# The shift of the modulated norms moved to GpSimd, the evictions of the output projections gathered on ScalarE

## What was changed

GpSimd gets riders of its own: it runs `modulate` (the shift) for all norms but those of the input, in its one program, which also issues the weight loads of the SwiGLU. In the SwiGLU it ticks five times behind each weight load from the fourth hidden chunk on (15 times, and all the ticks of the output projection, behind the third). ScalarE loses these shifts and takes the odd chunks of the output projections' evictions, which VectorE did. In the key projections GpSimd ticks at the head and the end of each block, and waits for its last shift ahead of its own memsets and of one of its multiplications.

```diff
@@ pe_prog, wout @@
-                    b = bk.take(("wo", l, gt, nch), wod if nch % 2 else wov, (l, gt, nch))
+                    b = bk.take(("wo", l, gt, nch), wov, (l, gt, nch))
@@ pe_prog, ffn @@
-                        pe.wait_ge(*nh.at((h_key(l, 1, gt), 7)))
+                        pe.wait_ge(*nhp.at((h_key(l, 1, gt), 7)))
@@ act_prog, norm @@
             rstd(no, 1)
-            for c in range(8):
-                yield from k.till("mod", c)
-                modulate(no, c)
@@ act_prog, wout @@
                 for nch in range(8):
-                    if nch % 2:
-                        side.tick()
-                        continue
                     act.wait_ge(*wom.at((l, gt, nch)))
@@ dve_prog, pre @@
-            pre_hist.append((nhd if by_dve else nh, (key, c)))
+            pre_hist.append((nhd if by_dve else nh if sub_layer is None else nhp, (key, c)))
@@ dve_prog, wout @@
                 for nch in range(8):
-                    if nch % 2:
-                        dve.wait_ge(*wom.at((l, gt, nch)))
-                        p = ps[bk.of[("wo", l, gt, nch)]][:, :n]
-                        o = out_chunk((l, 0), nch, grp, lt, n)
-                        if bias is None:
-                            dve.tensor_copy(o, p).then_inc(*wod.inc((l, gt, nch)))
-                        else:
-                            dve.tensor_scalar(o, p, cv(bias, nch), None, ALU.add).then_inc(*wod.inc((l, gt, nch)))
                     if n == 512 or nch % 2:
                         side.tick()
@@ pool_prog @@
+        side = Riders()
+
+        def norm(no, plan):
+            key, sub_layer, (l, s), (gt, grp, lt, n, v) = jobs[no]
+            k = Clock(plan)
+            for c in range(8):
+                yield from k.till("mod", c)
+                pool.wait_ge(*nt.at((key, c)))
+                pool.tensor_scalar(HB[grp][:, c, lt:lt + n], ntmp[c % 4][:, :n], 1.0, B_(l, s, c, v), ALU.mult, ALU.add
+                                   ).then_inc(*nhp.inc((key, c)))
+                last_mod.append((key, c))
+
+        def own_done():
+
+            pool.wait_ge(*nhp.at(last_mod[-1]))
+
+        def wout(l):
+            for (gt, grp, lt, n, v) in ATT_BLOCKS:
+                side.push(norm(job_no[((l, 0), gt)], NORM_AT[gt]), 0)
+                side.tick(8 if n == 512 else 4)
@@ pool_prog, ffn @@
                             pool.dma_start(out=awb1[ng % 4][:], in_=ada_w_d[1, ng]).then_inc(*aw1_ld[ng % 4].inc(ng, 16))
+                    if gi == 0 and hc == 2:
+                        wout(l)
+                        side.tick(15)
+                    elif gi or hc > 2:
+                        side.tick(5)
                 for nch in range(8):
                     if len(d_hist) >= 2:
                         pool.wait_ge(*dnm.at(d_hist[-2]))
                     s = len(d_hist) % 2
                     pool.dma_start(out=wdb[s][:], in_=wdn_d[l, nch]).then_inc(*wdn_ld[s].inc((l, gi, nch), 16))
                     d_hist.append((l, nch, lastb))
+                    side.tick(len(blocks))
+                for i, (gt, lt, n, v) in enumerate(blocks):
+                    if l == 0:
+                        side.push(norm(job_no[((l, 1), gt)], out_plan(l, gi, i)), 0)
@@ pool_prog, key projections @@
+            if bi == 3:
+                side.drain()
+            side.tick(10)
...
+                own_done()
                 pool.tensor_tensor(krf[64:96, :n], krf[64:96, :n], rk[2][64:96, :n], ALU.mult).then_inc(*kp.inc(("r", gt)))
...
+            side.tick(4)
```

More of the change, by code:

```diff
@@ L474, in build_pass @@
     nhd = sig("norm_modulated_dve")
+    nhp = sig("norm_modulated_pool")
     ntp = sig("out_scaled")
@@ L499, in build_pass @@
     wom = sig("wout_summed")
-    wov = sig("wout_evacuated_even")
-    wod = sig("wout_evacuated_odd")
+    wov = sig("wout_evacuated")
     wgu_ld = [sig("gate_up_w_loaded%d" % i) for i in range(3)]
@@ L883, in pe_prog @@
                 side.drain()
-            pe.wait_ge(*nh.at((h_key(1, 0, gt), 7)))
+            pe.wait_ge(*nhp.at((h_key(1, 0, gt), 7)))
             h = QM[grp]
@@ L1127, in norm @@
                 if s == 0:
-                    act.wait_ge(*wov.at((l, gt, 2 * i)))
-                    act.wait_ge(*wod.at((l, gt, 2 * i + 1)))
+                    act.wait_ge(*wov.at((l, gt, 2 * i + 1)))
                 elif i == 0:
@@ L1160, in wout @@
                         act.activation(o, p, AF.Identity, bias=cv(bias, nch), scale=1.0).then_inc(*wov.inc((l, gt, nch)))
-                    if n == 512:
+                    if n == 512 or nch % 2:
                         side.tick()
@@ L1851, in pool_prog @@
         last_q = []
+        last_mod = []
+        side = Riders()
[14 more added lines that the diff above has]
+                side.tick(8 if n == 512 else 4)
         def rope_rows(pool, bi):
@@ L1944, in pool_prog @@
         pool.memset(VG[:, :, 64:128], 1.0).then_inc(*vm1.inc("VG"))
+        pool.wait_ge(*vm1.at("VG"))
         for g in range(2):
@@ L1965, in pool_prog @@
                 pool.wait_ge(*kp.at(("k", gt)))
+                own_done()
                 pool.tensor_tensor(krf[64:96, :n], krf[64:96, :n], rk[2][64:96, :n], ALU.mult).then_inc(*kp.inc(("r", gt)))
+                pool.wait_ge(*kp.at(("r", gt)))
             pool.wait_ge(*kd.at(("kdone", gt)))
```

## The computation

```python
D_MODEL = 1024
DEPTH = 2
FFN_HIDDEN = 2816

def _modulate(h, shift, scale):
    return h * (1.0 + scale[:, None, :]) + shift[:, None, :]

def _swiglu(h, wg, wu, wd):
    return (jax.nn.silu(h @ wg) * (h @ wu)) @ wd
...
    for l in range(DEPTH):
        ...
        hs = _modulate(_rmsnorm(xs, norm_pre[l, 0]), ms[:, 0], ms[:, 1])
        ...
        xs = xs + ms[:, 2][:, None, :] * _rmsnorm(os_, norm_post[l, 0])
        fs = _modulate(_rmsnorm(xs, norm_pre[l, 1]), ms[:, 3], ms[:, 4])
        xs = xs + ms[:, 5][:, None, :] * _rmsnorm(_swiglu(fs, ffn_w_gate[l], ffn_w_up[l], ffn_w_down[l]), norm_post[l, 1])
```

## The kernel as it stood

| | before |
|---|---|
| time, median of 3 runs | 2766.79 us (2761.39 to 2841.47) |
| the profiled execution, time | 2756.74 us |
| its span, slowest core | 2755.2 us |
| TensorE busy | 2407.9 us (87%) |
| ScalarE busy | 1337.5 us (49%) |
| VectorE busy | 1143.1 us (41%) |
| GpSimd busy | 178.8 us (6%) |
| chain that ended last | TensorE 72%, VectorE 8%, ScalarE 7%, issue 5%, DMA 5%, GpSimd 1% |

### Profiler output for the unedited kernel

The page is one execution under the profiler, slowest core; times in us unless marked ns, Lnnn a source line. Parts: engine busy times, 40 slices in busy tenths (PEclk is TensorE's granted clock), DMA queues, the critical chain, the costliest instruction groups (busy, mean ns, idle before and its releaser), DMA issues.

```text
span 2755.2 us, 39253 instructions; the slowest of 8 cores (2738.8 to 2755.2 us)
## 1 busy us (share of the span) xinstructions
PE 2407.9 (87%) x13152; PEld 1186.9 (43%) x13152; DVE 1143.1 (41%) x1716; ACT 1337.5 (49%) x1860; POOL 178.8 (6%) x254
## 2 busy tenths in 40 slices
PE   1779998899998999657769999999998999999994
PEld 0345544455554455323323333333343455555551
DVE  3332546542005310464645566676545621043204
ACT  1533446431126311455569999999956611142112
POOL 1000000011000000312210000000000000000000
PEclk9889999999999999879889999999999999999997
DMA  9442452887234533522100000000133643446333
GB/s 186 124 88 39 97 106 105 192 166 144 53 64 122 130 60 59 118 97 66 41 18 1 1 1 1 1 1 1 31 115 123 176 93 62 76 97 164 60 54 101
DMA packets 106398, 222.78 MB, mean 81 GB/s; under 512 B 15840, under 2 KB 40896, under 8 KB 105824
## 3 DMA queue, kind: packets, MB, share of 16 engines
q0 software_dynamic: 28640, 109.70, 22.9%
q1 hardware_dynamic: 77568, 110.58, 12.3%
HBM read 277.94 MB, written 43.06 MB: 117 GB/s over the span
## 4 chain that ended last, share of the span: by engine, by line
PE 72%; DVE 8%; ACT 7%; issue 5%; DMA 5%; POOL 1%; SPq 1%; DVEq 0%; ACTq 0%; POOLq 0%
PE psum L701 25%; PE psum L719 14%; PE psum L1022 10%; PE psum L1040 9%; DMA xblk<-x 4%; PE psum L677 3%; PE psum L626 2%; PE psum L755 2%; DVE ntmp L1801 2%; DVE tpost L1421 2%; PE psum L770 2%; ACT nsqB L1084 1%; PE psum L781 1%; ACT nsqA L1084 1%; DVE ntmp L1436 1%
## 5 line engine op out<-in xcount | busy, mean ns | idle before, releaser
L701 PE MATMUL psum<-HB,wgu 128*128 128x512 bf16 (+1 forms) x4224 | 781.9, 346 | 0.0
L1392 ACT ACTIVATE pT<-psum 128x1024 bf16<-128x1024 f32 (+1 forms) x608 | 560.6, 999 | 33.7 <-PE psum L1022 27.3
L701 PEld LDWEIGHTS psum<-HB,wgu 128*128 128x128 bf16 x4224 | 414.1, 99 | 349.9 <-issue 9.0
L1514 DVE TENSOR_TENSOR actb<-psum,tmpf 128x512 bf16<-128x512 f32 (+1 forms) x264 | 158.9, 602 | 703.5 <-PE psum L701 640.2
L719 PE MATMUL psum<-actb,wdb 128*128 128x512 bf16 (+1 forms) x2112 | 381.4, 344 | 0.7 <-DVE actb L1514 0.7
L1171 ACT ACTIVATE tmpf<-psum 128x512 f32<-128x512 f32 (+1 forms) x264 | 137.8, 523 | 461.9 <-PE psum L701 461.6
L1801 DVE RECIPROCAL ntmp<-psum 64x512 f32<-64x512 f32 x80 | 268.4, 3355 | 159.3 <-PE psum L1040 158.6
L719 PEld LDWEIGHTS psum<-actb,wdb 128*128 128x128 bf16 x2112 | 206.6, 98 | 175.0 <-issue 0.9
L1178 ACT ACTIVATE HB<-psum 128x512 bf16<-128x512 f32 (+1 forms) x96 | 50.5, 526 | 334.6 <-PE psum L719 334.6
L626 PE MATMUL psum<-nsqB,ones_b 128*128 128x512 bf16 (+1 forms) x192 | 60.1, 401 | 141.8 <-ACT nsqB L1084 140.4
L1022 PE MATMUL psum<-QG,KG 128*128 128x512 bf16 (+1 forms) x608 | 178.2, 374 | 5.3 <-ACT pT L1392 4.3
(11 more groups left out here) (240 smaller groups left out, 2247.5 us busy)
## 6 DMA issues: line engine op xcount, KB each, us to landing
wgu<-wgu POOLq DMA_DIRECT2D x88, 512.0 KB, 6.4
x_scr<-xblk SPq DMA_DIRECT2D x12, 2048.0 KB, 7.6
xblk<-x_scr SPq DMA_DIRECT2D x12, 2048.0 KB, 11.9
wdb<-wdn POOLq DMA_DIRECT2D x32, 704.0 KB, 6.2
xblk<-x SPq DMA_DIRECT2D x8, 2048.0 KB, 10.7
awbx<-ada_w POOLq DMA_DIRECT2D x24, 512.0 KB, 13.0
awb<-ada_w POOLq DMA_DIRECT2D x16, 512.0 KB, 17.9
y<-xblk SPq DMA_DIRECT2D x4, 2048.0 KB, 7.7
```

What stands on the lines that cost most here:

```text
L701: i = pe.matmul(ps[b][:, :n], wgu[s][:, kc, half * 128:(half + 1) * 128], HB[gi][:, kc, lt:lt + n], start=(kc == 0), stop=(kc == 7))
L1392: act.activation(pT[u % 4][:, :, :n], psum[:, b:b + 2, :n], AF.Exp, scale=0.125 if HEADS[j][0] == "g" else 96.0 ** -0.5).then_inc(*pe_x.in ...
L1514: dve.tensor_tensor(actb[:, hc, lt:lt + n], ps[ffn_bank(l, gi).of[("u", l, hc, gt)]][:, :n], tmpf[t_i % 4][:, :n], ALU.mult).then_inc(*hid ...
```

## Forecast, written ahead of the run

Where the change acts, TensorE was taken to bound the kernel, with short stops for ScalarE's squares. 2767 us + 54 (late weight tiles) + 8 (clock, rotary products) - 12 (relief) = 2817 us, range 2782 to 2856.

## Measured

The kernel now needs 3.8% more time.

| | before | after |
|---|---|---|
| median of 10 runs | 2765.78 us | 2867.43 us |
| ratio after/before | | 1.0378 (95%: 1.0366 to 1.0390) |
| span of the profiled execution | 2755.2 us | 2864.2 us |
| TensorE busy | 2407.9 us (87%) | 2416.5 us (84%) |
| ScalarE busy | 1337.5 us | 1284.7 us |

The change makes the kernel 3.8% slower, some 104 us. The medians contain disturbed runs; the ratio leaves them out.

The account below looks back on a forecast made before the run.

Parts of the forecast that it names:

- The main cause, as named: SwiGLU on GpSimd: the next weight tile's load stands behind shifts whose inputs VectorE makes in the middle of the current chunk.
- nine stops of 6 us, 54 us: Nine riders, three in each layer's first SwiGLU group, three in layer 0's second: TensorE stops 6 us each, 54 us.
- The landing of a late tile: SwiGLU weight loads: a tile takes 6.4 us to land, so one issued at about 863.5 lands near 870.5.
- The stops where TensorE had none of its own: SwiGLU riders where TensorE had no stop before: each loses 6 to 9 us to the late weight tile.
- Lower clock behind the stops and later rotary products: 8 us: Lower clock behind TensorE's stops and GpSimd's later rotary products between the layers add about 8 us.
- 12 us given back by the relief of ScalarE and VectorE: Fewer TensorE stops in the two output projections and between the layers give back 12 us in all.
- The other side: SwiGLU tiles arrive in time because riders run ahead of plan, and stops vanish with ScalarE's relief: 2750 us.

## Review

### Why the prediction was right in its mechanism and wrong in its size

The prediction was 2817 us with a range of 2782 to 2856 us; measured were 2867 us. The change cost twice what was forecast.

**The main cause, as named.** The shifts belong to riders (the norm of one block of tokens, done in steps between the matmuls of the SwiGLU). GpSimd works through one program in order, and the change put shifts, whose inputs VectorE makes in the middle of the current chunk, ahead of the load of the next chunk's weights. Three numbers show it: TensorE's waits for those tiles went from none to 112.9 us; with the same work but each load issued two hidden chunks earlier against the shifts, the kernel took 1.0006 times the time of before; and with only the waits put into GpSimd's program, ScalarE still doing every shift, it took 1.0328 times. The Trainium skill, "TensorE: Matmul & The Clock Gate", table at its head, calls the queue of GpSimd strictly first in, first out, eight deep. As to the order the trace agrees: in the kernel with the waits alone, a load stood 36.07 us behind a wait for VectorE and went out at 2266.20, though TensorE had ended the chunk that used its slot by 2227.1.

**The step that failed: nine stops of 6 us, 54 us.** The prediction gave TensorE nine stops for weight tiles that come late, of 6 us each. It was 11 stops of 10.3 us on average, 112.9 us, 59 us more. Some 30 us of that is the landing of the tiles, the rest how many stops there were and how late the loads went out.
- The landing of a late tile. 6.4 us was taken, the median over all loads. Over the 11 stops it took 100 us from issue to TensorE's start, where 11 times 6.4 us is 70. VectorE's last scaled chunk of a rider also releases SyncE's load of an x block, 0.4 to 2.1 us ahead of the late tile. With a 2 MB load beside it the tile took 10.0 to 11.7 us (six stops), with one of 1 MB 6.0, 8.4 and 10.0 us, with none 5.3 and 5.4 us. With eight of the nine x loads held back until the weights had landed, the tiles beside those took 5.4 to 7.4 us, the waits for weights were 30 us shorter, and the kernel took 17 us less. The median was that of loads in other places; a load that is moved meets the transfers of its new place. The Trainium skill, "DMA: Bandwidth & Descriptors", section "Issuing engines are not separate DMA queues", says that transfers started by different engines run on the same 16 DMA engines and interleave, so that starting them from several engines saves only the time to start them; these landings agree with it.
- The stops where TensorE had none of its own. The prediction worked out one rider in layer 0's second group, where TensorE already waited for ScalarE's squares: 4 to 5 us on top, and 4.1 us came on top of a wait of 8.1 us. For riders without such a wait it said 6 to 9 us. But its own figures, TensorE's chunk ended at 859.0 and the tile landed at 870.5, make 11.5 us there. The six stops behind the output projections, with no wait of that kind, were 11.6 to 15.7 us: the load went out 0.6 to 4.5 us after TensorE had ended its chunk, and the whole landing came on top. The five of layer 0's second group were 4.1 to 8.2 us.
- Two riders of layer 0's second group stopped TensorE twice, since their shifts span two hidden chunks: 11 stops, not nine.
- The work in front. GpSimd's shift takes 0.94 us against 0.64 us on ScalarE, and a late load is issued behind two to eight of them. The kernel with the waits alone had 28 us less of waits for weights and took about 14 us less.

**Lower clock behind the stops and later rotary products: 8 us.** Only the clock can be read. The gate and up matmuls were busy 797.4 us, up from 781.9 us, for the same instructions: 15.5 us more, nearly twice the whole term. Stretches of the changed kernel around its stop at 2261 us, in layer 1, show where (us, then busy us and instructions of each engine, granted clock, DMA share, GB/s):

```profile
2256.00:2261.00 5.00, 5.00 (x32) 2.93 (x31) 4.21 (x9) 1.40 (x3) 1.72 (x2) 1.00 0.02 5
2261.00:2276.00 15.00, 0.49 (x5) 0.20 (x2) 4.52 (x6) 0.10 (x1) 7.35 (x8) 0.60 0.54 139
2276.00:2281.00 5.00, 4.93 (x12) 1.75 (x13) 0.00 (x0) 0.60 (x1) 0.00 (x0) 0.50 0.71 213
2281.00:2286.00 5.00, 4.88 (x24) 2.08 (x23) 2.33 (x5) 1.08 (x2) 0.00 (x0) 1.00 0.00 0
```

After 14.57 us of waiting the granted clock is 0.50, the 1.2 GHz level, for the first 5 us, and TensorE gets through 12 matmuls of 512 columns; in the next 5 us, at a granted clock of 1.00, it gets through 24, the last few of them narrower. Sixteen matmuls of 512 columns took 5.67 to 6.13 us behind several stops, against 3.61 us undisturbed. The later rotary products were not separated. The kernel with the loads first has them too and takes the time of before, so a cost of theirs could only be one that something else in the change gives back.

**12 us given back by the relief of ScalarE and VectorE: nothing in sum.** ScalarE lost 53 us of work, and its squares held TensorE up 12 us less in the changed kernel. But with the loads put right that fell away too: 143.3 and 32.1 us of waits for squares there, against 140.4 and 37.6 us before, and a ratio of 1.0006. In the changed kernel ScalarE's idle time ahead of the squares of x rose from 138.1 to 183.4 us, and what of it was waiting for VectorE's additions into x from 70.3 to 117.8 us: a lighter ScalarE waits longer for the same input. That the plan's ticks on VectorE set that input is argued, not tested.

**The other side** was that the riders would run ahead of their plan, so that the tiles come in time (2750 us). They can't run ahead: VectorE makes `ntmp` at the same tick, behind its product of that chunk, and GpSimd waited 412 us for it.

### What to carry to other kernels

An engine that looks 6% busy may still be critical through what its queue issues: before adding work to a queue that prefetches, ask when the inputs of that work exist, and issue the next loads ahead of it, by at least the landing time. Here one hidden chunk of lead (8.8 us where TensorE is undisturbed: 14 of them took 123.1 us) took the waits from 112.9 to 6.3 us, and two took them away. When a load is moved in time, take its landing from what else starts at that moment, not from the median, and look for other transfers that the same event releases. And work out a stop once for each situation: the place with a wait of its own hides most of a late load, a place without one shows all of it.

### What the hardware showed that was not expected

VectorE's scaling became slower, though its instructions are unchanged: 733 ns on average against 656 ns, and up to 1174 ns for one, where the longest was 752 ns in the kernel in which GpSimd only waits and ScalarE does the shifts. There both the scaling and the addition into x had their old lengths; in the changed kernel the addition went from 608 to 637 ns.

The changed kernel's trace shows that it is GpSimd's shifts, running beside them, that stretch them. Of the scalings of 512 columns, those that overlap a shift in time took 923 ns on average, and those that overlap none 745 ns, 753 ns at most. It works both ways: a shift of 512 columns with VectorE busy beside it took 1155 ns on average and up to 1635 ns, and the few with VectorE idle took 690 ns, no more than ScalarE's 714 ns. So GpSimd is not slow at this operation; the two engines are slow at it together.

The Trainium skill, "SBUF — State Buffer", section "Who interferes with whom", has it that a VectorE instruction with two SBUF inputs contends with a GpSimd instruction that reads SBUF. That agrees with these lengths, as the scaling and the addition each read two full-width tiles in SBUF. On VectorE it adds up to 17.6 us of scaling, 5.6 us of additions and 4.8 us of the scaling ahead of the addition, 28 us in all. That eats most of the 30 us of evictions that VectorE gave up: its busy time went from 1143.1 to 1142.6 us.
